# VectorE's order in the RG-LRU rounds of a hybrid diffusion backbone: the convolution read, both drive products and the second modulation half placed ahead of the scans

### What does this kernel compute?

```python
def _bi_rglru(x, lp, h0):                 # x is already convolved, 4 taps
    for d in range(2):
        r = sigmoid(x @ wa[d] + ba[d]);  i = sigmoid(x @ wx[d] + bx[d])   # block-diagonal
        log_a = -LRU_C * softplus(-lam[d]) * r
        a = exp(log_a)
        b = sqrt(-expm1(2 * log_a)) * (i * x)
        h[d] = _linear_scan(a, b, h0[:, d], reverse=(d == 1))
    return h[0] + h[1]

def _conformer_conv(x, lp):
    a, g = split(x, 2)
    u = _dwconv(a * sigmoid(g), conf_dw_w, conf_dw_b, 15)      # 31 taps
    return silu(_layer_norm(u, ...))

mod = silu(cond) @ w_mod[l] + b_mod[l]    # six vectors of 1024 per layer
```

### What was edited?

The function that made a drive product and its scan is split in two. In each round VectorE now reads "cc" of the round before first, then makes both products (with their edges), and only then scans both directions. In the last round it also reads the second half of the modulation, and derives its vectors, between the products and the scans, where this stood behind the last sum.

```diff
-    def dve_scan(dve, l, c, d):
+    def dve_drive(dve, l, c, d):
         a, i_ = Ab[d], Ib[c % 2][d]
         dve.wait_ge(root_ok, (l, c, d))
         dve.wait_ge(ix_ok, (l, c, d))
         dve.tensor_tensor(i_, Sb[d], i_, ALU.mult).then_inc(b_ok, (l, c, d))
         edge = segs(a)[:, 1:4, 0:1] if d == 0 else segs(a)[:, 0:3, SEG - 1:SEG]
         dve.tensor_tensor(edge, *by_flag(edge), ALU.mult).then_inc(edge_ok, (l, c, d))
+
+    def dve_scan(dve, l, c, d):
+        a, i_ = Ab[d], Ib[c % 2][d]
         dve.wait_ge(b_ok, (l, c, d))
         dve.wait_ge(edge_ok, (l, c, d))
...
             dve_glu(dve, l, c)
-            dve_scan(dve, l, c, 0)
             if c > 0:
                 dve_conv_out(dve, l, c - 1)
+            dve_drive(dve, l, c, 0)
+            dve_drive(dve, l, c, 1)
+            if c == 3:
+                dve_mod_b(dve, l)
+            dve_scan(dve, l, c, 0)
             dve_scan(dve, l, c, 1)
             dve_final(dve, l, c)
             dve.tensor_tensor(lruT[:, c, :], Ib[c % 2][0], Ib[c % 2][1], ALU.add).then_inc(lru_ok, (l, c))
-        dve_mod_b(dve, l)
```

### What did one profiled run look like?

The page is one execution under the profiler, slowest core; times in us unless marked ns, Lnnn a source line. Parts: engine busy times, 40 slices in busy tenths (PEclk is TensorE's granted clock), DMA queues, the critical chain, the costliest instruction groups (busy, mean ns, idle before and its releaser), DMA issues.

```text
span 1387.1 us, 18855 instructions; the slowest of 8 cores (1375.1 to 1387.1 us)
## 1 busy us (share of the span) xinstructions
PE 1194.0 (86%) x6468; PEld 542.2 (39%) x6578; DVE 818.9 (59%) x1139; ACT 709.4 (51%) x856; POOL 217.4 (16%) x247
## 2 busy tenths in 40 slices
PE   3298878698999699999997887768999789999994
PEld 2143333243444244444443333323444334444443
DVE  2084777754444787782277567665444588776144
ACT  2327777553225666442353677755333666543253
POOL 1231011101100033331024001200000013333000
PEclk9599998899999799999998998979999989999997
DMA  9987427527985244632068432651446405553002
GB/s 205 155 111 121 62 38 134 97 52 97 128 125 89 49 82 82 109 67 42 1 106 115 82 55 63 128 106 24 80 86 111 90 0 110 105 103 63 0 9 113
DMA packets 63437, 117.82 MB, mean 85 GB/s; under 512 B 11184, under 2 KB 46448, under 8 KB 59504
## 3 DMA queue, kind: packets, MB, share of 16 engines
q0 software_dynamic: 46480, 95.10, 43.5%
q1 hardware_dynamic: 16864, 21.50, 5.5%
HBM read 196.01 MB, written 6.32 MB: 146 GB/s over the span
## 4 chain that ended last, share of the span: by engine, by line
PE 68%; DVE 10%; issue 8%; ACT 6%; DMA 6%; SPq 1%; DVEq 0%; ACTq 0%; POOL 0%; POOLq 0%
PE ps L141 67%; ACT sb_arena L147 5%; DVE sb_arena L150 3%; DVE sb_xT L150 3%; DMA sb_wsl<-wts 2%; DMA sb_wsl<-w_in_ext 2%; DMA sb_arena<-x 2%; ACT L147 1%; PE ps L144 1%; DVE sb_arena L162 1%; DVE sb_xT L156 1%; DVE sb_arena L153 1%; SPq L174 1%; ACT sb_confT L147 1%; DVE sb_arena L165 1%
## 5 line engine op out<-in xcount | busy, mean ns | idle before, releaser
L141 PE MATMUL ps<-sb_hT,sb_wsl 128*128 128x512 bf16 x2691 | 618.4, 387 | 47.6 <-DVE sb_modT L150 15.4
L141 PEld LDWEIGHTS ps<-sb_hT,sb_wsl 128*128 128x128 bf16 x2752 | 273.1, 100 | 387.4 <-issue 80.5
L156 DVE SCALAR_TENSOR_TENSOR sb_arena<-ps,sb_vecs,sb_arena 128x1020 f32<-128x1020 f32 x176 | 220.3, 1273 | 50.7 <-ACT sb_arena L147 50.6
L147 ACT ACTIVATE sb_arena<-ps,sb_vecs 128x1024 f32<-128x1024 f32 x98 | 116.9, 1195 | 148.0 <-PE ps L141 65.3
L147 ACT ACTIVATE sb_arena<-ps,sb_hbm 128x512 f32<-128x512 f32 x96 | 65.8, 688 | 159.8 <-PE ps L141 153.6
L156 DVE SCALAR_TENSOR_TENSOR sb_arena<-sb_arena,ps 128x512 f32<-128x512 f32 x96 | 65.4, 685 | 129.7 <-PE ps L141 129.5
L141 PE MATMUL ps<-sb_arena 128*128 128x512 bf16 (+5 forms) x591 | 118.5, 340 | 26.2 <-ACT sb_arena L147 18.2
L147 ACT ACTIVATE sb_arena<-sb_xT 128x512 bf16<-128x512 f32 x128 | 73.0, 621 | 130.0 <-DVE sb_xT L156 123.5
L147 ACT ACTIVATE sb_arena<-ps 128x512 f32<-128x512 f32 (+4 forms) x140 | 88.0, 647 | 77.6 <-PE ps L141 68.4
L156 DVE SCALAR_TENSOR_TENSOR sb_xT<-ps,sb_der,sb_xT 128x512 f32<-128x512 f32 x64 | 47.6, 749 | 122.4 <-PE ps L141 116.6
L174 POOL DMA_DIRECT2D sb_wsl<-wts x71 | 39.5, 557 | 477.4 <-PE ps L141 448.3
(11 more groups left out here) (110 smaller groups left out, 1231.7 us busy)
## 6 DMA issues: line engine op xcount, KB each, us to landing
sb_wsl<-wts POOLq DMA_DIRECT2D x30, 1024.0 KB, 9.3
sb_wsl<-w_mod POOLq DMA_DIRECT2D x24, 1024.0 KB, 13.9
sb_wsl<-wts POOLq DMA_DIRECT2D x16, 768.0 KB, 10.5
sb_upad<-sb_confT SPq DMA_DIRECT2D x128, 71.3 KB, 3.8
sb_wsl<-wts POOLq DMA_DIRECT2D x16, 384.0 KB, 6.6
sb_arena<-wts POOLq DMA_DIRECT2D x8, 704.0 KB, 12.6
sb_wsl<-wts POOLq DMA_DIRECT2D x8, 704.0 KB, 6.6
sb_arena<-x SPq DMA_DIRECT2D x8, 512.0 KB, 19.3
```

The costliest lines, as they stand in the source:

```text
L141: return Ins(self.e and self.e.matmul(out, lhsT, rhs, start=start, stop=stop))
L147: return Ins(self.e and self.e.activation(out=out, in_=in_, func=func, **kw))
L156: return Ins(self.e and self.e.scalar_tensor_tensor(out=out, in0=in0, scalar=scalar, in1=in1, op0=op0, op1=op1))
```

### How long did it take before?

| | before |
|---|---|
| median of 3 runs | 1389.81 us (1384.76 to 1459.34) |
| profiled execution, its own time | 1388.72 us |
| span of its slowest core (cores 1375.1 to 1387.1) | 1387.1 us |
| TensorE busy | 1194.0 us (86%) |
| VectorE busy | 818.9 us (59%) |
| ScalarE busy | 709.4 us (51%) |
| GpSimd busy | 217.4 us (16%) |
| share of TensorE matmuls in the chain that ended last | 67.4% |

### What happened to the run time?

New time over old: 0.9963, so close to no change.

The changed kernel takes 1381.84 us in the median against 1387.85 us for the kernel before, a ratio of 0.9963 with a 95% interval of 0.9955 to 0.9971: about 5.1 us less (0.0037 x 1387.85), between 4.0 and 6.2. The medians are over all executions, while ratios and their intervals leave out those in which the cores of one die ran longer at a lower granted clock. The profiled execution's slowest core spans 1380.4 us (before: 1387.1).

What follows compares the result with a forecast made beforehand. The prediction took TensorE's waits, through ScalarE's tanh for VectorE's products and sums, to bound the rounds: 2 x (3.7 gained - 1.1 lost) = 5.2 us, from 1389.8 to 1384.6; predicted 1384.5 us, between 1378 and 1391.

Steps and rivals of the forecast that it cites:

- That 5 us of freed wait: Between rounds: convolution read ends 5 us earlier for the third gate product, not the round; the fourth waits for ScalarE's first tanh.
- The held product: VectorE's drive product, held beside GpSimd's tap product, runs 227.9 to 229.1; if not held, a transition gains about 3.4 us.
- The gain per transition: Between rounds, the next convolution on TensorE starts earlier: 1.9 us booked, 1.8 for the second, so 3.7 us per layer.
- The modulation: Last round into the merge: its small operations, about 1.1 us, stand ahead of the last sum; 1.1 us lost per layer.
- The sum: Whole kernel: 2 x (3.7 - 1.1) = 5.2 us less, from 1389.8 to 1384.6.

### Why was the prediction right, and where its terms were off?

**The cause of the gain is the convolution read ahead of the scans.** Before, TensorE's third gate product waited 5.1 us, twice per layer, until VectorE had read the packed convolution out of the PSUM banks it needed, behind a product and a scan. With only that read moved, the kernel took 1381.84 us (0.9956 of the time before, 0.9931 to 0.9981), the time of the whole change (1381.84 us, 0.9963), against 1387.64 us before. With only the modulation moved it took 1386.81 us (0.9989, 0.9968 to 1.0010), no measurable difference. Making both products first shortened no transition between rounds.

**That 5 us of freed wait is worth only a fraction: right.** The prediction followed the fourth gate product to ScalarE's first tanh and from there to VectorE's first drive product, which now stands behind the read. The trace after shows just that wait: 3.58 us for ScalarE before the fourth gate product and 0.40 us before the next 4-tap convolution, 4.0 us where 5.1 us had been. A run with the first product put ahead of the read confirms the chain: tanhs and convolution started about 1.8 us earlier. That kernel took 1378.08 us (0.9933, 0.9908 to 0.9958); how much of its further 4 us comes from the chain isn't shown, since TensorE then waited 1.5 to 4.8 us for shifted rows that a DMA brings.

**The held product: mechanism right, size too big.** The prediction took it that VectorE's first drive product would be held until GpSimd's tap product (it makes the weights of a later packed convolution) ended, 2.9 us after that began, so for 1.7 us. It was held for 0.6 us (1.83 us against 1.22 us). GpSimd's 2.92 us before was itself a held instruction, begun 0.07 us after a VectorE product; beside the convolution read, which has its tensor in PSUM, it takes 1.90 us. In the run with the product first it took 2.91 to 2.92 us in the first transition, begun just behind a product, and 1.90 us in the second, begun beside the read, on every core and in both layers. The Trainium skill's page "SBUF — State Buffer", section "Who interferes with whom", says that a VectorE instruction with two inputs in SBUF and a GpSimd instruction that reads SBUF exclude each other, that whichever starts first holds the other off until it ends, and that one SBUF input alone, outside VectorE's two-port modes, doesn't contend. The trace agrees: the product ended 1.09 us after GpSimd (231.21 against 230.12), about its own length, and the read beside it was not lengthened (1.28 us against 1.26 us before).

**A term left out: the table load.** The prediction let the tanh follow the product after 0.1 us. ScalarE loads a table first, and the load stands behind the same wait: product end 231.21, load 231.28, tanh 232.57, so 1.36 us. This and the hold that was too long nearly cancel: the tanhs were put 4.3 us behind the start of GpSimd's instruction and came 4.35 us behind. The Trainium skill's page "ScalarE: Activation LUTs", section "What ACT_TABLE_LOAD costs", gives about 1283 ns for the load, which the trace shows (1.28 us), and 1380 ns of drain on top, which it does not: the tanh starts 1.29 us after the start of the load. Nor does it where the load follows another instruction at once: in the kernel before one ends at 243.94, the load starts at 243.96 and the next instruction at 245.25.

**The gain per transition.** A transition runs from the start of one packed 31-tap convolution to the next; two of them lie in each layer. Booked were 1.9 and 1.8 us; the medians over cores and layers show 0.85 us (21.67 to 20.82) and 2.09 us (21.01 to 18.92), 2.9 us per layer instead of 3.7. In the first, the next 4-tap convolution did start 1.8 us earlier counted from GpSimd's instruction (6.62 us against 8.37 us), but took 3.28 us instead of 2.59 us: TensorE had restarted 1.0 us ahead of it instead of 1.65 us, and ran more of it at the lower of its two levels. In the second, which has no 4-tap convolution, the 32 products that follow took 8.35 us instead of 8.85 us, at a higher granted clock. In this order, the first transition before and after, then the second before and after (stretch, length, TensorE's busy time and matmuls, granted clock, DMA share, GB/s):

```profile
233.31:235.74 2.43, 2.43 (x9) 0.71 1.20 269
234.84:237.96 3.12, 3.12 (x9) 0.54 1.18 254
254.90:263.75 8.85, 8.85 (x33) 0.79 0.18 43
255.40:263.75 8.35, 8.35 (x32) 0.83 0.26 64
```

The prediction carried no term for the clock there.

**The modulation: loss right, then given back.** The prediction booked 1.1 us lost per layer, because the modulation's small operations now delay the last sum of scans, for which ScalarE's first tanh of the merge waits. The stretch into the merge, from the third packed convolution of a layer to the fourth, grew by 1.03 us (28.74 to 29.77), and by 1.29 us with the modulation moved alone. But from the start of the first Conformer product of the merge the same 40 matmuls took 8.71 us instead of 10.02 us. They started after the same wait (1.91 and 1.92 us), and the granted clock was 1.00 in that stretch against 0.86: before, the first of them ran at the lower level (16 took 4.98 us instead of 3.61 us). So the move costs nothing that the times show. What sets the level there is open. It isn't the modulation's place alone: with the product first and the modulation early too, the stretch took 10.32 us, and with the read alone 11.48 us. In the changed kernel itself it took 10.3 to 11.2 us on three of the 16 (eight cores, two layers), the three whose first transition had waited longest for DMA (0.83 to 1.65 us), and 8.6 to 9.4 us on the others. That points to the order of time some 70 us earlier, but no run shows it.

**The sum.** 2 x (3.7 - 1.1) was 5.2 us; measured are about 5.1 us (4.0 to 6.2). The medians of the stretches give 2 x (2.9 - 1.0 + 1.3) = 6.4 us, but medians don't add up as means do; by the means it is 2 x (0.61 + 2.08 - 1.04 + 0.96) = 5.2 us. That the total fits so closely is luck: the first transition was booked 1.3 us too high (five of its 16 also waited for DMA, up to 1.65 us), the second 0.3 us too low, and the 1.0 us at the Conformer product not at all.

### What carries over to other kernels?

When a wait is taken away, follow the engine to its next wait before booking the gain: here 5.1 us of freed wait left TensorE 1.2 to 1.3 us less idle time per transition (0.9 and 2.1 us less time with the clock's part), because the following gate product hung on another engine. Order a queue by what others wait for: here the product that starts ScalarE's chain did best ahead even of the read that TensorE waits for (about 4 us under the changed kernel), with the scans behind both. Then look for the wait that comes next: in that run it was a DMA. A recorded duration may contain a wait: take an instruction's length where nothing runs beside it.

### What did the runs show of the hardware that was not expected?

The same GpSimd instruction took 2.92 us when a VectorE product with two SBUF inputs had begun 0.07 us earlier, and 1.90 us beside a VectorE read of PSUM; the wait stands inside the recorded duration. ScalarE's table load (1.28 us) isn't hidden in the wait of the instruction that needs it, but follows that wait. And the same 10 us of TensorE work behind the same 1.9 us of idle ran at a granted clock of 0.86 in one kernel and 1.00 in the other, a difference of 1.2 us that no edit near it explains.
